# Spreading six weight loads over six tiles of the output stage of a hybrid attention and mixture-of-experts layer

### Which function is being tuned?

```python
h = h + jnp.concatenate([out_a, out_b, out_c], axis=-1) @ w_out      # (1024, 1024) rows x model
hn = rms_norm(h, ffn_norm_g).reshape(b * s, d)
h = h + hierarchical_moe(hn, w_router_group, b_router_group, w_router_expert,
                         b_router_expert, w_gate, w_up, w_down)       # top-2 of 32 SwiGLU experts
```

### What does the change do?

The first expert's chunks, all six issued at the second tile in the kernel before, are issued one at a time, at the second to the seventh tile. The wait for `w_lo` stays ahead of the first. Within a tile each chunk stands where the six stood: behind the load of the mix rows and ahead of the store of `h`.

```diff
                     load_m(t + B)
                 if t == 1:
                     sp.wait_ge(w_lo, KD)
-                    for j in X.CHUNKS:
-                        X.load(sp, 0, j)
+                if 1 <= t <= len(X.CHUNKS):
+                    X.load(sp, 0, X.CHUNKS[t - 1])
                 sp.wait_ge(h_done, 2 * (t + 1))
 
                 sp.dma_start(d["out"][t * P:(t + 1) * P, :], h[:, t % B, :]).then_inc(h_out[t % B], 16)
```

### What does the profiler show before the change?

The page is one execution under the profiler, slowest core; times in us unless marked ns, Lnnn a source line. Parts: engine busy times, 40 slices in busy tenths (PEclk is TensorE's granted clock), DMA queues, the critical chain, the costliest instruction groups (busy, mean ns, idle before and its releaser), DMA issues.

```text
span 1420.3 us, 18289 instructions
## 1 busy us (share of the span) xinstructions
PE 1254.7 (88%) x6280; PEld 1024.9 (72%) x6280; DVE 846.8 (60%) x1071; ACT 707.8 (50%) x824; POOL 350.4 (25%) x374
## 2 busy tenths in 40 slices
PE   5899999997489999758993699999999999999993
PEld 2677877776368888647883588888787777777772
DVE  4233334433534444443557588888888888888871
ACT  4233444433533333222213477777777777777761
POOL 1122111110122433210123133322333333233320
PEclk9899999999789999769996799999999999999997
DMA  6100000000621110138331699999999999999971
GB/s 217 37 23 23 23 23 23 1 8 21 230 85 38 52 60 24 45 114 325 119 105 54 217 372 373 369 368 367 362 354 355 353 365 359 358 368 354 358 258 43
DMA packets 58210, 269.90 MB, mean 190 GB/s; under 512 B 14752, under 2 KB 16560, under 8 KB 33584
## 3 DMA queue, kind: packets, MB, share of 16 engines
q1 hardware_dynamic: 48432, 252.41, 47.3%
q0 software_dynamic: 9728, 16.82, 4.8%
HBM read 256.31 MB, written 29.65 MB: 201 GB/s over the span
## 4 chain that ended last, share of the span: by engine, by line
DMA 23%; PE 19%; DVE 7%; issue 4%; ACT 3%; POOL 0%; SPq 0%; DVEq 0%; POOLq 0%; ACTq 0%
DMA weights_raw<-w_gate_dram 20%; PE pair L98 6%; PE pair L99 5%; PE pair L100 5%; DVE expert_l L1607 4%; DVE e_xtl L1823 2%; ACT e_xth L1722 2%; PE pair L1344 1%; DMA o_m<-mix_dram 1%; PE bank L1379 1%; DMA e_xg<-hn_dram,e_ix 1%; PE pair L1768 1%; PE bank L1775 0%; DMA e_ident<-ident_dram 0%; DMA row_dram<-o_pair,o_dest 0%
## 5 line engine op out<-in xcount | busy, mean ns | idle before, releaser
L1607 DVE TENSOR_TENSOR expert_l<-weights_raw,expert_h 128x2048 fp32r<-128x2048 f32 x192 | 429.3, 2284 | 27.9 <-ACT expert_h L1603 27.6
L1603 ACT ACTIVATE expert_h<-weights_raw 128x2048 fp32r<-128x2048 f32 x192 | 365.2, 1913 | 118.2 <-DMA weights_raw<-w_gate_dram 70.0
L98 PE MATMUL pair<-expert_h,e_xth 128*128 128x512 f32 x512 | 208.0, 406 | 19.7 <-DVE e_xtl L1823 19.5
L100 PE MATMUL pair<-expert_h,e_xtl 128*128 128x512 f32 x512 | 204.1, 399 | 0.0
L99 PE MATMUL pair<-expert_l,e_xth 128*128 128x512 f32 x512 | 203.7, 398 | 0.0
L98 PEld LDWEIGHTS pair<-expert_h,e_xth 128*128 128x128 f32 x512 | 97.6, 191 | 49.1 <-issue 23.0
L1698 POOL DMA_INDIRECT out_dram<-e_y,e_ix_y x32 | 92.6, 2893 | 142.0 <-ACT e_y L1732 142.0
L100 PEld LDWEIGHTS pair<-expert_h,e_xtl 128*128 128x128 f32 x512 | 97.0, 190 | 23.2
L99 PEld LDWEIGHTS pair<-expert_l,e_xth 128*128 128x128 f32 x512 | 97.2, 190 | 21.1
L98 PE MATMUL pair<-expert_h,e_hth 128*128 128x512 f32 x256 | 103.2, 403 | 7.6 <-DVE e_htl L1827 7.6
L496 DVE TENSOR_TENSOR pair<-pair,a_bias 128x256 f32<-128x256 f32 x56 | 24.1, 431 | 139.9 <-PE pair L422 139.8
(11 more groups left out here) (274 smaller groups left out, 2319.5 us busy)
## 6 DMA issues: line engine op xcount, KB each, us to landing
weights_raw<-w_gate_dram SPq DMA_DIRECT2D x64, 1024.0 KB, 12.6
weights_raw<-w_up_dram SPq DMA_DIRECT2D x64, 1024.0 KB, 12.9
weights_raw<-w_down_dram SPq DMA_DIRECT2D x64, 1024.0 KB, 13.1
a_raw<-w_in_dram SPq DMA_DIRECT2D x8, 768.0 KB, 5.8
weights_raw<-w_in_dram SPq DMA_DIRECT2D x8, 640.0 KB, 5.4
a_x<-x_dram SPq DMA_DIRECT2D x8, 512.0 KB, 3.6
b_x<-x_dram SPq DMA_DIRECT2D x8, 512.0 KB, 3.3
weights_raw<-w_out_dram SPq DMA_DIRECT2D x8, 512.0 KB, 3.7
```

What stands on the lines that cost most here:

```text
L98: pe.matmul(out, ah, bh, start=first, stop=False, skip_group_check=True)
L100: return pe.matmul(out, al, bh, start=False, stop=last, skip_group_check=True)
L1603: act.activation(self.part(self.h, j), self.part(self.raw, j), ACT.Copy).then_inc(self.hi[j], 1)
L1607: eng.tensor_tensor(self.part(self.l, j), self.part(self.raw, j), self.part(self.h, j).bitcast(F32), ALU.subtract).then_inc(self.lo[j], 1)
```

### How long did it take before?

| | |
|---|---|
| median of 3 runs | 1423.75 us (1420.6 to 1425.4) |
| the profiled execution | 1422.05 us, its span 1420.3 us |
| mean granted TensorE clock | 0.939 |
| TensorE busy | 1254.7 us, 88% |
| VectorE busy | 846.8 us, 60% |
| ScalarE busy | 707.8 us, 50% |
| DMA moved | 269.90 MB, mean 190 GB/s |
| output stage, within the span | about 617 to 757 us |

### Did it help?

Change in run time: -0.62%.

| | before | after |
|---|---|---|
| median | 1423.75 us (1420.6 to 1425.73, 5 runs) | 1414.37 us (1413.34 to 1415.62, 5 runs) |
| the profiled execution | 1422.05 us, span 1420.3 | 1415.01 us, span 1413.2 |
| mean granted TensorE clock | 0.939 | 0.944 |

The ratio after to before is 0.9938, with a 95% interval from 0.9923 to 0.9953. Predicted were 1415.5 us.

What follows compares the result with a forecast made beforehand. TensorE was taken to pace the output stage. Removing 5.4 us of wait and 3.0 us of clock loss sums to 8.4 us, taken as 8.2, giving 1415.5 us, range 1411.5 to 1419.5.

Steps and rivals of the forecast that it cites:

- The wait goes: Output stage, fifth tile: TensorE's idle time while its mix rows land behind six 1 MB chunks disappears, saving 5.4 us.
- The clock comes back: Output stage, stretch after the wait: TensorE runs at clock 1.00 instead of 0.85, 15.00 us instead of 18.00, saving 3.0 us.
- No new wait: Later tiles' mix rows: one chunk does not delay them beyond their slack; 6.7 us known to suffice, 8.8 us there.
- The fear: Five tiles' chunks each delay their mix rows 2.6 us past the slack, 13 us in all, 1428.6 us; slower given 0.02.
- The end moves with the stage: Routing and the experts hang on the output stage's end, so all later work moves up as a whole; 8.2 us taken.

### Why was the prediction right, and what it left loose?

The main cause: in the kernel before, 0.5 MB of mix rows for the fifth tile stood in SyncE's DMA queue behind what was left of the first expert's six 1 MB chunks, and behind three transfers of 0.5 MB that had queued up after them. They took 14.03 us to land, and left TensorE, the engine that paces this stage, idle for 5.4 us; it then worked for a while at the lower clock and lost another 2.8 us. One chunk per tile took both away: the output stage fell from 136.45 to 128.32 us, and the kernel from 1423.75 to 1414.37 (ratio 0.9938, 0.9923 to 0.9953).

**The wait goes: 5.4 us.** This was read from a stretch in which TensorE was busy for 14.59 of 20.00 us, and 5.41 us came back. That it was the place in the queue was argued, not shown, ahead of the result. Three runs show it. With the six chunks issued together again, but at the seventh tile, where no mix rows follow, the kernel took 1413.89 us, and a tile under 365 GB/s took 14.07 us against 14.08 under 75. With the burst left at the second tile and only the fifth tile's mix rows put on ScalarE's queue, it took 1414.1 us, although the DMA engines moved 396 GB/s in that tile. With five chunks there instead of six, the rows landed 2.2 us earlier, TensorE was idle for 3.27 us and the kernel took 1418.51 us. So the gain is from what stands behind the burst, and not from evening out the traffic.

The Trainium skill, "DMA: Bandwidth & Descriptors", section "Queues, rings and completion order", says that each DMA engine takes turns between the queues that have work, packet by packet, and takes each ring's descriptors in ring order. By that rule the rows pass the backlog once they are in another queue, and the trace agrees in that: 8.6 us to landing in place of 14.03. It is still more than the 4 to 7 us that were expected of such turns, and why is open.

**The clock comes back: 3.0 us.** The forecast had TensorE restart at the lower clock after the wait, at a price of 3.0 us. The term was slightly too large, 3.0 where 2.79 was measured: it compared an 18.00 us stretch with a 15.00 us one as the same work, though their borders did not lie on the same instructions (90 matmul records against 86). Cut at the same instructions, it is 16.88 us at a granted clock of 0.84 against 14.09 at 1.00. The forecast took 8.2 for its sum of 8.4 as a margin for such borders, and 8.13 came. That the lower of the two levels (1.2 GHz) follows from TensorE's own idle time, and not from the transfers, was shown by keeping it busy with 22 matmuls whose result is thrown away: the next stretch then ran at 1.00 and took 14.37 us, with the late rows and the burst still in place.

The Trainium skill, "TensorE: Matmul & The Clock Gate", section "HAM oscillation — how this bites in real kernels", describes a wait on a DMA that makes TensorE start its next work at the lower clock. The trace of the kernel before agrees: after 5.41 us of idling TensorE began at a clock of 0.50. With five chunks ahead of the rows and 3.27 us of idling it differs: TensorE began at 1.00, and the clock fell within the next 0.8 us.

**No new wait: 6.7 us of slack used, 8.8 there.** The forecast reckoned that mix rows are wanted 8.8 us after their issue, and that 6.7 us had been enough for one set with six chunks behind it. No wait came, so the step held. The fear was that each later tile's chunk would hold up its mix rows (five times 2.6 us, 1428.6 us). After the change the trace has no wait of TensorE on mix rows, and tiles of 14.98 us: the rows are issued ahead of their tile's chunk, and the chunk of the tile before is issued over 12 us ahead of them and lands in at most 8.6 us. The five sets of rows issued from 646 us on took 4.5 to 7.3 us to land. The longest, issued at 688.72 and wanted at 697.6, used 7.3 of 8.9 us; so the margin was 1.6 us there and not the 2.1 us that the forecast's 6.7 of 8.8 gave. The 6.7 us was the time until TensorE took up those rows, which had landed after 4.9 us; it was no bound for the other tiles, and why the one set took 7.3 us is open.

**The end moves with the stage.** The stage gave 8.13 us; the ratio puts the whole at 0.0062 x 1423.75 = 8.8 us, with an interval of 6.7 to 11.0 us. The medians differ by 9.4, and the profiled executions by 7.0. That the whole moved with the stage fits these figures, but they can't show it to 1 us, as the wait itself varies: in another execution with the same burst the rows took 14.94 us to land. The 1 us between the forecast of 1415.5 and the 1414.37 measured is inside what executions of one kernel differ by (1413.34 to 1415.62), and nothing more is to be read from it.

### What carries over to other kernels?

When a prefetch that nobody needs soon is issued in one go, look at what the same queue is given next and when that is wanted: the price is the bytes ahead of it, less its slack, and a tile later also the clock. It can be avoided in more than one way, all worth the same here within what executions differ by (1414.37, 1413.89 and 1414.1 us): spread the prefetch, issue it after the last urgent load, or give the urgent load another queue. A mean DMA share doesn't show such a wait: it was 1.01 both with the wait and, once the rows had their own queue, without it. A single landing time of 14 us among others of 4 to 5 does.

### What did the runs show of the hardware?

- A load of 0.5 MB issued into a full set of DMA engines (396 GB/s) landed in 8.6 us from a queue of its own, against 14.03 us from the queue that held the backlog. The second queue gave no more bandwidth (396 GB/s against 406), but it gave the urgent load an earlier turn.
- The loss by the clock was not all or nothing. After 5.41 us of idling the next 14.09 us of work took 2.79 us more, after 3.27 us of idling 1.88 us more, and after 1.31 us, behind the extra matmuls, 0.28 us more at a clock of 1.00.
- After the shorter idle time TensorE began its work at a clock of 1.00 (671.24 to 671.50 us) and only then fell to 0.50 (672.00 to 674.75), back at 1.00 from 675.25. After the longer one the clock was at 0.50 (671.00 to 671.50) before TensorE began at 672.26, and until 677.50. The loss is roughly half of the time worked at 0.50.
